# Two interludes an item instead of three in the attention of a two-layer block: the value product moves to the step of the next logits

**Profile.** One profiled execution on the slowest core, in us unless ns is written; L12 is line 12 of the kernel. 1 busy time (PEld: TensorE's weight loads), 2 busy tenths in 40 slices (PEclk: granted clock), 3 DMA queues, 4 the chain that ended last, 5 costly groups with the idle time before them and its releaser, 6 DMA issues.

```text
span 2670.5 us, 32432 instructions
## 1 busy us (share of the span) xinstructions
PE 2535.0 (95%) x12034; PEld 2093.5 (78%) x12034; DVE 1482.2 (56%) x2354; ACT 1082.7 (41%) x1762; POOL 103.0 (4%) x135
## 2 busy tenths in 40 slices
PE   7999999999999999999999999999998999699995
PEld 5877877888878778888888878778886788578884
DVE  4545644444455445663444453667755445689985
ACT  5454423222224454342222233343343323377773
POOL 1000001000000000000000000010000001001111
PEclk9999999999999999999999998999998999899997
DMA  5212263222322212334222222212111324399994
GB/s 173 80 63 72 99 205 100 94 94 95 104 84 80 78 56 75 103 125 138 94 94 94 95 70 77 93 62 84 64 64 52 112 89 126 136 347 397 399 392 177
DMA packets 154503, 336.26 MB, mean 126 GB/s; under 512 B 12578, under 2 KB 59810, under 8 KB 153760
## 3 DMA queue, kind: packets, MB, share of 16 engines
q1 hardware_dynamic: 142496, 287.62, 31.2%
q0 software_dynamic: 9600, 38.85, 4.5%
q10 hardware_dynamic: 2304, 8.39, 0.8%
HBM read 319.03 MB, written 23.10 MB: 128 GB/s over the span
## 4 chain that ended last, share of the span: by engine, by line
PE 85%; DVE 7%; ACT 4%; issue 2%; DMA 2%; SPq 0%; ACTq 0%; POOL 0%; DVEq 0%; POOLq 0%
PE bank L834 25%; PE bank L836 25%; PE bank L835 25%; ACT whi L1444 2%; PE bank L1204 2%; DVE wlo L1957 2%; PE bank L992 1%; PE bank L1176 1%; PE bank L1016 1%; DMA raw<-in_w_out 1%; PE bank L1191 1%; PE bank L856 1%; DMA x<-in_x 1%; ACT p L1737 1%; DVE win L2172 1%
## 5 line engine op out<-in xcount | busy, mean ns | idle before, releaser
L1957 DVE TENSOR_TENSOR wlo<-raw,whi 128x2048 fp32r<-128x2048 f32 (+2 forms) x177 | 399.4, 2259 | 542.4 <-ACT whi L1444 541.9
L834 PE MATMUL bank<-whi,nThi 128*128 128x512 f32 (+1 forms) x1408 | 582.7, 414 | 9.9 <-DVE wlo L1957 9.6
L1444 ACT ACTIVATE whi<-raw 128x2048 fp32r<-128x2048 f32 (+2 forms) x177 | 333.6, 1888 | 612.4 <-PE bank L836 588.4
L836 PE MATMUL bank<-whi,nTlo 128*128 128x512 f32 (+1 forms) x1408 | 555.2, 394 | 0.0
L835 PE MATMUL bank<-wlo,nThi 128*128 128x512 f32 (+1 forms) x1408 | 553.5, 393 | 0.0
L834 PE MATMUL bank<-nThi,whi 128*128 128x512 f32 x864 | 341.4, 395 | 1.0 <-DVE nTlo L1985 1.0
L836 PE MATMUL bank<-nThi,wlo 128*128 128x512 f32 x864 | 337.9, 391 | 0.0
L835 PE MATMUL bank<-nTlo,whi 128*128 128x512 f32 x864 | 337.7, 391 | 0.0
L834 PEld LDWEIGHTS bank<-whi,nThi 128*128 128x128 f32 x1408 | 278.6, 198 | 71.5 <-issue 14.0
L836 PEld LDWEIGHTS bank<-whi,nTlo 128*128 128x128 f32 x1408 | 278.1, 197 | 56.0
L835 PEld LDWEIGHTS bank<-wlo,nThi 128*128 128x128 f32 x1408 | 279.6, 199 | 46.1
(11 more groups left out here) (411 smaller groups left out, 3628.3 us busy)
## 6 DMA issues: line engine op xcount, KB each, us to landing
raw<-in_w_in SPq DMA_DIRECT2D x144, 512.0 KB, 4.6
rawx<-in_w SPq DMA_DIRECT2D x96, 512.0 KB, 7.8
raw<-in_w SPq DMA_DIRECT2D x96, 512.0 KB, 6.7
raw<-in_w_ffn_in SPq DMA_DIRECT2D x88, 512.0 KB, 4.6
raw<-in_w_ffn_out SPq DMA_DIRECT2D x44, 512.0 KB, 4.0
raw<-in_w_out SPq DMA_DIRECT2D x24, 512.0 KB, 4.7
raw<-in_w_gate SPq DMA_DIRECT2D x24, 512.0 KB, 4.3
y_rows<-ysb ACTq DMA_DIRECT2D x16, 512.0 KB, 8.0
```

Of the source, the lines that this page charges most:

```text
L834: nc.tensor.matmul(o, lh, rh, start=first, stop=False)
L836: return nc.tensor.matmul(o, ll, rh, start=False, stop=last)
L1444: return nc.scalar.activation(whi[:, s, 0:width], raw[:, s, 0:width], ACT.Copy)
L1957: return v.tensor_tensor(wlo[:, s, 0:width], raw[:, s, 0:width], whi[:, s, 0:width].bitcast(F32), ALU.subtract)
```

**Old kernel.**

- time, median of 3 runs: 2668.46 us (2666.04 to 2671.99)
- the profiled execution's own time: 2672.38 us
- its span: 2670.5 us
- mean granted TensorE clock: 0.975
- TensorE busy: 2535.0 us (95%)
- VectorE busy: 1482.2 us (56%)
- ScalarE busy: 1082.7 us (41%)
- share of TensorE in the chain that ended last: 85%
- stretch 96 to 345 us, which holds the attention of layer 0: TensorE busy: 241.21 of 249.00 us

**Computes.**

```python
for i in range(2):                                   # two layers
    proj = rmsnorm(x) @ w_in[i]                      # u, q, k, v, g_a, g_b
    q, k = rotary(rmsnorm(q)), rotary(rmsnorm(k))    # 4 heads x 2 components x 512 tokens x 128
    for each head h and block b of 128 queries:      # chunk-causal mask
        p0, p1 = softmax(q0 @ k0.T * scale), softmax(q1 @ k1.T * scale)
        o[h, b] = (p0 - lam * p1) @ v[h]             # 128 x 256
    o = rmsnorm(o) * (1 - lam_init)
    x = x + (sigmoid(g_a) * pool(u) + sigmoid(g_b) * o) @ w_out[i]
    x = x + (silu(gate) * up) @ w_ffn_out[i]
# then a second block: three other attentions, a memory branch, and a routed mixture of experts
```

**Change tried.** The value product of item k - 1 is issued after the first tile of item k, ahead of that item's logits, and no longer after its second tile. ScalarE follows the same order: the two operations on the result of item k - 1 stand ahead of the exponentials of item k. VectorE's order is as it was: the maxima of item k in the first step, its mixing in the second. The turning of the weights stays after the third tile.

```diff
@@ TensorE, hook of a slot
                     k, step = att_step(att_block(name, half, j))
+                    if step == 0 and 1 <= k <= len(ATT1):
+                        values(l, k - 1)
                     if step == 0 and k < len(ATT1):
                         logits(l, k)
-                    if step == 1 and 1 <= k <= len(ATT1):
-                        values(l, k - 1)
                     if step == 2 and k < len(ATT1):
                         weights(l, k)
@@ ScalarE, behind
                 k, step = att_step(att_block(name, half, j))
+                if step == 0 and 1 <= k <= len(ATT1):
+                    result(l, k - 1)
                 if step == 0 and k < len(ATT1):
                     exps(l, k)
-                if step == 1 and 1 <= k <= len(ATT1):
-                    result(l, k - 1)
                 if step == 2 and k < len(ATT1):
                     turned_weights1(l, k)
```

**After the run.** The kernel needs nearly the same time, 0.17% more.

The changed kernel takes 2674.12 us (median of 20 runs, 2669.74 to 2679.39), the kernel before 2669.54 us (20 runs, 2666.04 to 2673.07). The ratio is 1.0017, 95% interval 1.0010 to 1.0024: slower by 0.17%, or 4.6 us between the medians (2.7 to 6.4 us by the interval).

What follows compares the result with a forecast made beforehand. TensorE was taken to bound the kernel, its waits costing time in the attention. Late logits (3.3 us) and bank 7 (1.8 us), with nothing from merging, sum to 5.1 us (0.19%) slower: 2673.5 us, between 2667.5 and 2679.

Steps and rivals of the forecast that it cites:

- Main cause: Attention items with two key blocks: logits 0.44 us later lengthen eight waits for the mixed weights, 3.3 us in all.
- The value products wait for bank 7: Attention: two old waits for copies of turned heads stay; a new one costs 0.9 us a layer, 1.8 us in all.
- Merging itself saves nothing: TensorE's attention interludes, 15 fewer a layer: one value product shows no border price, so merging alone saves about nothing.
- The rival: Interlude borders cost more: 0.3 us saved at 30 interludes is 9 us, kernel 2664.5 us; faster by over 0.2%: 0.10.

**Why the prediction was right, and where its sizes were off.**

The forecast was 2673.5 us with a sum of 5.1 us; measured were 2674.12 us and 4.6 us between the medians. That they agree so closely is in part luck: by the traces two terms were larger than forecast and one was missing, and a saving that the forecast put at nothing made up for part of it. Point by point:

- **Main cause: late logits hold up a chain that TensorE already waited for.** Each item's value product stood behind the second tile of the next item before, and stands ahead of that item's logits now. The forecast was that this delays the exponentials, then ScalarE's rounding of a weight unit, VectorE's remainder of it and the mixing of the two softmax components, and so lengthens eight waits of TensorE for the mixed weights by 0.4 us each, 3.3 us. (8 times 0.4 is 3.2; 8 times the 0.44 us of the value product is 3.5.) The trace shows 16.3 us of such waits after and 12.3 before, 4.0 us more; at one of them 1.54 for 1.02 us. With the value product moved back at the items with two key blocks alone, which is where those waits are, they were 13.0 us and the kernel took 2668.76 us. With the logits put ahead of the value product in the same interlude, and the storing of the result kept behind the rounding, they were 13.6 us and the kernel took 2668.27 us, ratio 1.0000 (0.9991 to 1.0009) to the kernel before. So 3.3 of the 4.0 us go back with the value product, as much as forecast, but not spread as forecast: three waits in each layer had grown by 0.51 to 0.52 us and went back to what they were, and the fourth did not.
- **The fourth wait of each layer hangs on another chain.** The forecast had all eight waits behind late logits. The last one in a layer went from 0.91 and 0.88 to 1.37 us, and with the value product moved back at that very item it was still 1.24 us. VectorE's work on the pooling window stands in its chain: from the row `poollo` below, VectorE works without a wait until 0.26 us ahead of the remainder of the weight unit that the mixing stands behind. Before, the turning of the weights of the item ahead, that work, and the turning that waits (start, us, operation, idle before), with the turning of the next item:

```profile
251.43 0.27 PE L1003 MATMUL bank<-ident,p 128*128 128x128 f32 x1
...
254.60 0.69 DVE L2184 TENSOR_TENSOR poollo<-win,poolhi 128x512 fp32r<-128x512 f32 x1
...
262.40 0.41 PE L1003 MATMUL bank<-ident,p 128*128 128x128 f32 x2 [0.91 <-DVE p L2109]
...
273.36 0.49 PE L1003 MATMUL bank<-ident,p 128*128 128x128 f32 x3
```

and after:

```profile
253.09 0.27 PE L1003 MATMUL bank<-ident,p 128*128 128x128 f32 x1
...
256.59 0.69 DVE L2184 TENSOR_TENSOR poollo<-win,poolhi 128x512 fp32r<-128x512 f32 x1
...
264.45 0.41 PE L1003 MATMUL bank<-ident,p 128*128 128x128 f32 x2 [1.37 <-DVE p L2109]
...
275.34 0.49 PE L1003 MATMUL bank<-ident,p 128*128 128x128 f32 x3
```

  The window work starts 3.17 us behind the first turning before and 3.50 us after, and 3.50 us also with the value product moved back at this item, so its 0.33 us are not from there. The window work ahead of it stood 1.24 us ahead of that turning before and 0.28 us after, so the delay seems to come from the interlude before, where the value product has four key blocks. No run moved that one alone; this cause is read from the rows and not shown by a run.
- **The value products wait for bank 7**, which in two slots a layer also holds turned (transposed) heads until ScalarE has copied them. Forecast: the two old waits behind such a turning remain, two new ones of 0.9 us appear, 1.8 us. The trace has four of 0.87 us where there were two. With those turnings of heads in bank 6 all four are gone and the kernel took 2667.15 us. The places were right; the price was not: a wait of 0.87 us moved the work behind it by 1.11 us, so two cost 2.2 us.
- **Merging itself saves nothing.** The forecast took no price of a border from one value product and put this term at nothing. The trace shows a small saving. From one turning of weights to the next, at the 16 items of both layers with neither a wait nor slow products, the changed kernel needs 0.01 to 0.08 us less, 0.05 on average; between the last two turnings of the rows above it is 10.89 us for 10.96. At 30 interludes that is an estimated 1.5 us saved, which the sum did not have. The rival, 0.3 us an interlude and 2664.5 us in all, is out: with 22 of 30 interludes merged and both kinds of waits removed the kernel still took 2667.15 us, ratio 0.9997 (0.9988 to 1.0006).
- **What was not in the sum: the clock after a wait.** TensorE's waits of 3.2 us before and 3.7 us after are followed by products at half clock, 0.43 us from start to start for 0.23, 11 of them in the attention of both layers before and 19 after. From the end of the wait to the turning of heads behind it are 4.43 and 4.61 us before, 4.59 and 5.58 after, so 1.1 us between these two traces. It varies: with the value product moved back at the two-block items, one of two waits of 3.2 us was followed by none and the other by 6. How much of the 4.6 us it makes on average is open.

In the attention of both layers the trace gives: 4.0 us of mixed waits, 1.7 us of bank waits with some 0.5 us behind them, 1.1 us of slow clock, less an estimated 1.5 us for the borders; that is 5.8 us against 5.95 measured. The rest of the kernel differs by chance as much as that (3.9 us in a stretch with the same code), so the medians of twenty runs carry the verdict, and the traces of single runs only its parts.

**What to carry to other kernels.**

Where engines run fixed orders, moving work on the busiest engine is priced by what stands behind it, not by how long it takes: find the waits that exist already, follow each back to its head, and ask whether the moved piece now stands ahead of that head. The head need not be in the same interlude: one wait in four was lengthened, as far as the rows show, from the interlude before. The same holds for the helper engine: the same two small operations cost nothing while ScalarE waited for the maxima, and 0.8 us a time, at six of the eight waits, between the exponentials and the rounding. An order that merges work should put the head of the longest chain first and the work that nobody waits for last, and give two steps that come to stand side by side different PSUM banks.

**What the hardware showed.**

- A wait can cost more than its idle row. 0.87 us shown was 1.11 us between the same two instructions (2.41 us with the wait, 1.30 without).
- Behind waits of 3.2 us and more TensorE's clock was mostly granted at half, 1.2 GHz in place of 2.4, for some products. With the logits put ahead of the value product, and the result's two operations between the exponentials and the rounding, the same followed one wait of 1.93 us. That kernel, 4.5 us from 219 us on (us, PE busy, mean granted clock, DMA share, GB/s):

```profile
219.00:223.50 4.50, 4.21 (x13) 0.62 0.35 117
```

  The kernel before, in the same stretch, behind a wait of 1.02 us:

```profile
219.00:223.50 4.50, 4.50 (x21) 1.00 0.09 33
```

  With the logits ahead seven products of that stretch stand 0.42 to 0.43 us apart; two of them:

```profile
220.25 0.63 PE L836 MATMUL bank<-whi,nTlo 128*128 128x512 f32 x1
220.67 0.63 PE L834 MATMUL bank<-whi,nThi 128*128 128x512 f32 x1
```

  The Trainium skill, "TensorE: Matmul & The Clock Gate" (Wait — 56ns, not 53.3ns?), has 426.7 ns from start to start for 512 columns on the cold array. The trace agrees, with 0.42 to 0.43 us. The same wait in layer 1 of that kernel, 1.92 us at 995.67 us, was followed by no slow product, so the size of a wait alone did not decide it.
